# An encoder trunk on eight cores: the order of stages over three sequences, and where the S5 tables are made

## The edit

The program becomes two loops over the sequences. The first runs norm, u and heads of all three; the second runs S5 output, output projection and FFN of each. Gated heads, transposed u and (for sequences 1 and 2) chunk sums of each sequence go to DRAM and come back in the second loop; the store and reload of the FFN's normed input, and the saved copy of the constant tables, are gone. There is no setup stage: the small S5 tables are computed on VectorE between the first 18 tiles of norm 0, the rotary angles on GpSimd there, the far tables in u 0 and in the first head's slots of sequence 0, the sum tables in the slots of its other heads. The taps' matmuls stand at eight places in u 0 and head 0, the transposes of the sum tables in norm 1, and the chunk sums of sequence 0 in u 1. Each complex product of the tables has three real products instead of four, in eight pieces instead of four. The scan of sequence 0 is spread over the heads of sequences 1 and 2; the scans of 1 and 2 stay in the FFNs.

```diff
+SIDE = (0, 1) + tuple(range(10, 20))
+
+
+def scan_ops(s, hh, n):
+    if s == 1:
+        if hh == 0:
+            return 1 if n >= 5 and n % 2 == 1 else 0
+        if hh == 1:
+            return 1 if n in SIDE else 0
+        if hh == 2:
+            return 0 if n not in SIDE else 1 if n < 16 else 2
+        if hh == 3:
+            return 2 if n in SIDE else 0
+        return 2 if n >= 10 else 0
+    if s == 2:
+        if hh == 0:
+            return 1 if n >= 5 and n % 2 == 1 else 0
+        if hh == 1:
+            return 1 if n in SIDE else 0
+        return 4 if hh == 2 and n in SIDE else 0
+    return 0
+
...
+SUM0_AT = {6: (0, 1, 2), 7: (3, 4, 5), 8: (6, 7, 8), 9: (9, 10, 11), 10: (12, 13, 14), 11: (15,)}
+FAR_U = {12: 0}
+FAR_M = {5: 1, 7: 2}
+FAR_H = {3: 3, 7: 4, 11: 5, 15: 6, 19: 7}
...
-    h2_d = nc.dram_tensor("h2_s", [128, 16384], BF16).ap()
-    mixr_d = nc.dram_tensor("mixr_s", [128, 8192], BF16).ap()
-    ub_d = nc.dram_tensor("ub_s", [128, 8192], BF16).ap()
-    sx_d = nc.dram_tensor("sx_s", [128, 8192], F32).ap()
-    cst_d = nc.dram_tensor("cst_s", [128, 4608], F32).ap()
+    mixr_d = [nc.dram_tensor("mixr%d_s" % i, [128, 8192], BF16).ap() for i in range(NSEQ)]
+    ub_d = [nc.dram_tensor("ub%d_s" % i, [128, 8192], BF16).ap() for i in range(NSEQ)]
+    sx_d = [None] + [nc.dram_tensor("sx%d_s" % i, [128, 8192], F32).ap() for i in range(1, NSEQ)]
...
                 sp_heads(sync, s)
-                if s > 0:
-                    sp_ffn(sync, s - 1)
+            for s in range(NSEQ):
                 sp_s5out(sync, s)
                 sp_outproj(sync, s)
-            sp_ffn(sync, NSEQ - 1)
+                sp_ffn(sync, s)
             for i in (13, 14, 15):
...
+            if s < NSEQ - 1:
+                sync.wait_ge(*st_ub[s])
...
+                load_wv(sync, s + 1)
+                sync.wait_ge(*g_rot[s, 3, 0, 3])
+                load_wu(sync, s + 1)
+                sync.wait_ge(*p_kv[s, 3, 6])
+                load_nmix(sync, s + 1)
+                store_mixr(sync, s)
+
+        def store_mixr(sync, s):
+            sync.wait_ge(*g_mixr[s, 3, 3])
+            sync.dma_start(out=mixr_d[s], in_=mixT[:, 0:4, :].rearrange("p k t -> p (k t)")).then_inc(*st_mixr(s))
 
         def sp_s5out(sync, s):
...
+        def pool_norm(gpsimd, s):
+            angles = pool_angles(gpsimd)
+            for i in range(0 if s == 0 else AHEAD, 16):
+                rstd(gpsimd, a_ss[s, i], g_rs(s, i), 0, i)
+                if s == 0:
+                    if 1 <= i < 13:
+                        h, part = divmod(i - 1, 3)
+                        if part == 0:
+                            convert_in(gpsimd, cv_h[h](0), unit_g(h), 1024 + h * 128, 128)
+                        elif part == 1:
+                            convert_in(gpsimd, cv_h[h](1), unit_q(1, h), 512 + h * 128, 128)
+                        else:
+                            convert_in(gpsimd, cv_h[h](2), unit_q(0, h), h * 128, 128)
+                    next(angles, None)
+            if s == 0:
...
+        def pool_angles(gpsimd):
+            def step(inst, *key):
+                inst.then_inc(*c_rope(*(key or (c_rope.n,))))
+                gpsimd.wait_ge(c_rope.sem, c_rope.n)
+
+            step(gpsimd.iota(out=ta, pattern=[[1, 2048]], base=0, channel_multiplier=0, allow_small_or_imprecise_dtypes=True))
+            yield
+            gpsimd.wait_ge(*c_act["invf"])
+            step(gpsimd.tensor_scalar(out=ta, in0=ta, scalar1=invf[:, 0:1], scalar2=1.0 / TWO_PI, op0=ALU.mult, op1=ALU.mult))
+            yield
+            step(gpsimd.tensor_single_scalar(out=tb_, in_=ta, scalar=0.25, op=ALU.add))
+            yield
+            for x, name in ((ta, "sin_arg"), (tb_, "cos_arg")):
+                step(gpsimd.tensor_single_scalar(out=t2_, in_=x, scalar=MAGIC, op=ALU.add))
+                yield
+                step(gpsimd.tensor_single_scalar(out=t2_, in_=t2_, scalar=MAGIC, op=ALU.subtract))
+                yield
+                step(gpsimd.tensor_tensor(out=x[:, 0:1024], in0=x[:, 0:1024], in1=t2_[:, 0:1024], op=ALU.subtract))
+                yield
+                step(gpsimd.tensor_tensor(out=x[:, 1024:2048], in0=x[:, 1024:2048], in1=t2_[:, 1024:2048], op=ALU.subtract), name)
+                yield
...
         def dve_program(vector):
-            dve_rope_tables(vector)
-            dve_s5_tables(vector)
-            dve_s5_weights(vector)
+            far.append(dve_far(vector))
+            dve_idents(vector)
             for s in range(NSEQ):
                 dve_norm(vector, s)
                 dve_u(vector, s)
                 dve_heads(vector, s)
-                if s > 0:
-                    dve_ffn(vector, s - 1)
+            for s in range(NSEQ):
                 dve_s5out(vector, s)
                 dve_outproj(vector, s)
-            dve_ffn(vector, NSEQ - 1)
...
+                gs = slice(q * 4, q * 4 + 4)
+                cs, cr, ci = (x[:, gs, :].unsqueeze(2).to_broadcast([128, 4, 16, 16]) for x in (Cs_, Cr_, Ci_))
+                er, ed, es = (x[:, gs, :].unsqueeze(3).to_broadcast([128, 4, 16, 16]) for x in EC)
+                tt(p0, cs, er, ALU.mult)
+                yield
+                tt(p1, ci, es, ALU.mult)
+                yield
                 if q >= 2:
+                tt(out[:, 0, :], prodD[0], prodD[1], ALU.subtract, "C", q, 0)
+                yield
+                tt(p1, cr, ed, ALU.mult)
+                yield
+                ops.scalar_tensor_tensor(out=out[:, 1, :], in0=prodD[0], scalar=-1.0, in1=prodD[1], op0=ALU.mult, op1=ALU.subtract).then_inc(*c_far("C", q, 1))
+                vector.wait_ge(c_far.sem, c_far.n)
+                yield
+
...
+            small = dve_s5_tables(vector)
             for i in range(18):
...
-                    done = SUMS_BY[i]
+                    next(small, None)
+                    next(small, None)
+                if s == 1 and i < 16 and i % 2 == 1:
+                    vector.wait_ge(*p_sT[i])
...
+                if s == 2 and 2 <= i < 14:
+                    scan_next(vector, 1)
...
-                    if s == 0:
-                        for m in range(m, m + SCAN_AT[hh][n]):
-                            scan_step(vector, s, 0, m // 4, m % 4)
-                            m += 1
+                    if s == 0 and hh == 0:
+                        for _ in range(2 if n % 4 == 1 else 1):
+                            next(far[0], None)
+                        if n == 19:
+                            for _ in far[0]:
+                                pass
+                            vector.wait_ge(*p_tap[31])
+                    if s == 0 and hh > 0 and (n in SIDE or n == 9):
+                        next(sums, None)
+                    scan_next(vector, scan_ops(s, hh, n))
+            if s == 0:
+                for _ in sums:
...
         def pe_program(tensor):
-            pe_setup(tensor)
             for s in range(NSEQ):
                 pe_norm(tensor, s)
                 pe_u(tensor, s)
                 pe_heads(tensor, s)
-                if s > 0:
-                    pe_ffn(tensor, s - 1)
+            for s in range(NSEQ):
                 pe_s5out(tensor, s)
                 pe_outproj(tensor, s)
-            pe_ffn(tensor, NSEQ - 1)
-
-        def pe_setup(tensor):
-            tensor.wait_ge(*c_dve["lag0"])
-            for g in range(32):
-                q, gl = divmod(g, 8)
-                if gl == 0:
-                    tensor.wait_ge(*c_dve["C", q, 1])
+                pe_ffn(tensor, s)
+
+        def pe_taps(tensor, q):
+            if q == 0:
+                tensor.wait_ge(*c_far["lag0"])
+            tensor.wait_ge(*c_far["C", q, 1])
...
-                if s == 0 and i in (8, 14):
-                    pe_sums(tensor, 2 if i == 8 else 3)
+                if s == 1 and i < 16:
+                    pe_sums(tensor, i)
...
+                if s == 1:
+                    for b in SUM0_AT.get(t, ()):
+                        pe_sum(tensor, 0, b)
+                if t0 <= t < t0 + 4:
+                    transposes(t - t0)
+                if s == 0 and t in FAR_U:
+                    pe_taps(tensor, FAR_U[t])
```

More of the change, by code:

```diff
@@ L247, in emit @@
[L247 to L263, removed]
@@ L272, in emit @@
-        t3_ = prod[0]
+        nd = M.alloc(384 * 4, F32)
+        nidx = M.alloc(1024, F32)
+        assert M.top <= MBASE + 16 * 1024
+        tapst = [at(8 + 4 * i, 4 * 496 * 2, BF16, "p (g m) -> p g m", g=4) for i in range(2)]
+        ta, tb_, t2_ = (at(kb, 8192, F32) for kb in (48, 56, 64))
+        FC = [at(48 + 8 * i, 8192, F32, "p (r m) -> p r m", r=2) for i in range(2)]
+        stgC = [at(64 + 4 * i, 4096, BF16, "p (r m) -> p r m", r=2) for i in range(2)]
+        BDr = [at(72 + 2 * i, 2048, F32, "p (g c) -> p g c", g=32) for i in range(2)]
@@ new lines, in emit @@
+        BDi = [at(76 + 2 * i, 2048, F32, "p (g c) -> p g c", g=32) for i in range(2)]
```

(210 more changed lines are left out.)

668 lines of the change are left out of this document (293 added, 375 removed).

## The computation

```python
D_MODEL = 1024; SEQ = 2048; RET_HEADS = 4; RET_CHUNK = 128
SSM_GROUPS = 32; SSM_GROUP = 16; SSM_STATE = 64; D_FF = 2816
# 8 prompt and 16 sample sequences of (2048, 1024), f32

def _retention_one_direction(q, k, v, log_gamma, strict):
    ...
    scores = jnp.einsum('bhncd,bhnmd->bhncm', qc, kc) * inner_decay[None, :, None]
    inner = jnp.einsum('bhncm,bhnme->bhnce', scores, vc)
    kv = jnp.einsum('bhncd,bhnce->nbhde', kc * zeta[None, :, None, :, None], vc)
    _, r_prev = lax.scan(step, jnp.zeros((b, h, dh, dh), jnp.float32), kv)   # chunk_decay * r + kv_n
    cross = jnp.einsum('bhncd,nbhde->bhnce', qc, r_prev) * xi[None, :, None, :, None]
    return (inner + cross).reshape(b, h, l, dh)

def _retention(q, k, v, g, gn_gain):
    # rotary on q and k; both directions; each head normed
    o = o.reshape(b, l, RET_WIDTH) * gn_gain.astype(jnp.float32)
    return (jax.nn.silu(g.astype(jnp.float32)) * o).astype(q.dtype)

def _s5(u, lam_re, lam_im, log_dt, b_re, b_im, c_re, c_im, d_skip, glu_w, glu_b):
    y = d_skip.astype(jnp.float32) * uf
    for d in range(2):                       # both directions
        ...
        bu_r = jnp.einsum('blgc,gnc->blgn', ug, bbr)
        bu_i = jnp.einsum('blgc,gnc->blgn', ug, bbi)
        _, _, xr, xi = lax.associative_scan(_complex_scan_combine, (a_r, a_i, bu_r, bu_i),
                                            axis=1, reverse=(d == 1))
        yd = (jnp.einsum('blgn,gcn->blgc', xr, c_re[d].astype(jnp.float32))
              - jnp.einsum('blgn,gcn->blgc', xi, c_im[d].astype(jnp.float32)))
        y = y + yd.reshape(bsz, l, SSM_WIDTH)
    y = jax.nn.gelu(y)
    gate = jax.nn.sigmoid(y @ glu_w.astype(jnp.float32) + glu_b.astype(jnp.float32))
    return (y * gate).astype(u.dtype)

def _conv_ffn(h, w_up, conv_w, conv_b, w_down):
    z = h @ w_up
    zp = jnp.pad(z, ((0, 0), (1, 1), (0, 0)))
    z = zp[:, :-2] * conv_w[0] + zp[:, 1:-1] * conv_w[1] + zp[:, 2:] * conv_w[2] + conv_b
    val, gate = jnp.split(z, 2, axis=-1)
    return (jax.nn.gelu(gate) * val) @ w_down

def _trunk(x, ...):
    h = _rms_norm(x, norm_mix[i])
    q, k, v, g, u = jnp.split(h @ w_in[i], [512, 1024, 1536, 2048], axis=-1)
    x = x + jnp.concatenate([_retention(q, k, v, g, ...), _s5(u, ...)], axis=-1) @ w_out[i]
    x = x + _conv_ffn(_rms_norm(x, norm_ffn[i]), w_up[i], conv_w[i], conv_b[i], w_down[i])
    return _rms_norm(x, norm_final)
```

## The kernel as it stood

| what | value |
|---|---|
| time, median of 3 runs | 2763.59 us (2758.0 to 2863.74) |
| span of the profiled execution (slowest core) | 2766.0 us |
| spans of the eight cores | 2749.8 to 2766.0 us |
| TensorE busy | 2427.2 us (88%) |
| VectorE busy | 1819.5 us (66%) |
| ScalarE busy | 1275.8 us (46%) |
| GpSimd busy | 875.1 us (32%) |
| weight load of TensorE (overlaps) | 1210.1 us (44%) |
| chain that ended last | TensorE 72%, VectorE 12%, issue 5%, ScalarE 5%, DMA 4% |
| L1885 (FFN up-projection matmuls) | 915.0 us busy, 381 ns each |
| L1866 (FFN down-projection matmuls) | 454.7 us busy, 379 ns each |
| L1685 (q, k, g projection matmuls) | 282.2 us busy, 396 ns each |

### One profiled run, no edit

One profiled execution on the slowest core, in us unless ns is written; L12 is line 12 of the kernel. 1 busy time (PEld: TensorE's weight loads), 2 busy tenths in 40 slices (PEclk: granted clock), 3 DMA queues, 4 the chain that ended last, 5 costly groups with the idle time before them and its releaser, 6 DMA issues.

```text
span 2766.0 us, 39639 instructions; the slowest of 8 cores (2749.8 to 2766.0 us)
## 1 busy us (share of the span) xinstructions
PE 2427.2 (88%) x12712; PEld 1210.1 (44%) x12936; DVE 1819.5 (66%) x2337; ACT 1275.8 (46%) x1929; POOL 875.1 (32%) x975
## 2 busy tenths in 40 slices
PE   0677676697987999999997987999999999999998
PEld 0344333444544444444544544444444544444443
DVE  6984999345455796697556455886797456754762
ACT  2353344645456552354355366552454355532541
POOL 4011456222066332233122066332232022322330
PEclk9999998687999999999998998999999999999999
DMA  9446564577464722423687402722423674323212
GB/s 137 113 140 160 92 79 56 175 223 229 162 83 121 236 77 77 168 77 122 215 295 251 160 24 96 236 77 84 160 77 137 229 251 140 127 71 113 77 46 99
DMA packets 126056, 379.68 MB, mean 137 GB/s; under 512 B 20928, under 2 KB 59456, under 8 KB 110016
## 3 DMA queue, kind: packets, MB, share of 16 engines
q1 hardware_dynamic: 86320, 343.07, 37.1%
q0 software_dynamic: 39536, 34.07, 9.3%
HBM read 311.32 MB, written 119.26 MB: 156 GB/s over the span
## 4 chain that ended last, share of the span: by engine, by line
PE 72%; DVE 12%; issue 5%; ACT 5%; DMA 4%; POOL 0%; DVEq 0%; SPq 0%; ACTq 0%; POOLq 0%; another core or an unknown queue 0%
PE ph L1885 31%; PE ph L1866 16%; PE ph L1824 5%; PE ph L1685 5%; PE ph L1628 3%; PE ph L1593 2%; ACT big L940 2%; PE ph L1807 1%; DVE big L1267 1%; DMA x_s<-big 1%; DMA y<-big 1%; DMA big<-wU_s 1%; DVE big L1379 1%; DVE big L1211 1%; DVE big L1419 1%
## 5 line engine op out<-in xcount | busy, mean ns | idle before, releaser
L1885 PE MATMUL ph<-big 128*128 128x512 bf16 x4139 | 915.0, 381 | 17.6 <-DMA big<-wU_s 10.3
L1885 PEld LDWEIGHTS ph<-big 128*128 128x128 bf16 x4224 | 414.4, 98 | 517.1 <-issue 23.9
L1866 PE MATMUL ph<-big 128*128 128x512 bf16 x2070 | 454.7, 379 | 2.2
L1504 DVE SCALAR_TENSOR_TENSOR big<-ph,big 128x1023 f32<-128x1023 f32 x264 | 338.3, 1281 | 129.8 <-ACT big L1059 71.6
L1866 PEld LDWEIGHTS ph<-big 128*128 128x128 bf16 x2112 | 206.6, 98 | 249.4 <-issue 0.4
L1685 PE MATMUL ph<-big 128*128 128x512 bf16 x1119 | 282.2, 396 | 17.4 <-DVE big L1360 15.4
L795 POOL TENSOR_TENSOR big<-big 128x1023 bf16<-128x1023 f32 x66 | 155.7, 2360 | 319.8 <-ACT big L1034 319.8
L718 POOL TENSOR_SCALAR big<-big 128x1 f32<-128x1 f32 x144 | 54.1, 376 | 618.4 <-ACT big L1041 376.3
L759 POOL TENSOR_TENSOR big<-big 128x512 bf16<-128x512 f32 x96 | 129.3, 1347 | 315.7 <-DVE big L1360 315.2
L1041 ACT ACTIVATE big<-big 128x1024 bf16<-128x1024 f32 x48 | 50.7, 1057 | 352.0 <-DVE big L1487 351.8
L1824 PE MATMUL ph<-big 128*128 128x512 bf16 x747 | 185.1, 402 | 4.9 <-DVE big L1439 2.4
(11 more groups left out here) (194 smaller groups left out, 3471.9 us busy)
## 6 DMA issues: line engine op xcount, KB each, us to landing
big<-wU_s SPq DMA_DIRECT2D x66, 1024.0 KB, 4.9
big<-x SPq DMA_DIRECT2D x96, 512.0 KB, 7.2
x_s<-big SPq DMA_DIRECT2D x48, 512.0 KB, 4.4
big<-x_s SPq DMA_DIRECT2D x48, 512.0 KB, 3.4
y<-big SPq DMA_DIRECT2D x48, 512.0 KB, 2.8
big<-wD_s SPq DMA_DIRECT2D x3, 5632.0 KB, 25.1
big<-s5sum_s SPq DMA_DIRECT2D x6, 2048.0 KB, 14.5
big<-s5far_s SPq DMA_DIRECT2D x6, 2048.0 KB, 13.1
```

The source lines that it names most:

```text
L1504: vector.scalar_tensor_tensor(out=A_[:, vg, p + 1:p + 1 + n], in0=z[:, 0:n], scalar=cw[:, ch, 0:1], in1=A_[:, vg, p + 1:p + 1 + n], op0=AL ...
L1866: inst = tensor.matmul(pbf(down_bank(i) + hf), lhsT=lhsT, rhs=wdn[:, c, hf * 512:(hf + 1) * 512], start=c == 0, stop=c == NCT - 1)
L1885: inst = tensor.matmul(ph[u % 2 * 2 + vg][:, hf * 512:(hf + 1) * 512], lhsT=wup[n % NWU][:, kt, vg, (c % 2) * 128:(c % 2 + 1) * 128], rhs= ...
```

## A guess before measuring

The prediction took TensorE, busy in 88% of the span, to bound nearly the whole kernel except its beginning. Two rounds and a tail 2222, first piece 365 and additions 50 gave 2637 us; predicted 2640, range 2590 to 2705.

## Timing with the edit

Change in run time: +2.6%.

The changed kernel took 2835 us (2834.52 and 2835.58 us) beside 2762 us before; the ratio is 1.0264, with a 95% interval from 1.0239 to 1.0289. The profiled execution took 2834.52 us; the slowest core's span is 2833.0 us. The forecast was 2640.

What follows compares the result with a forecast made beforehand.

Steps and rivals of the forecast that it cites:

- S5 output, output projection and FFN cost the same in the new order: Second loop: these stages, 578 us in the tail before, were carried over unchanged within 2222 us for two rounds and tail.
- TensorE's start-up wait of 94 us goes away: Kernel start: TensorE waited 94 us for the first S5 tables; the new first piece counted some 25 us until the first matmul.
- The first sequence's norm, u and heads take 365 us, tables included: Sequence 0 with table work: put at 365 us, from steady 244, some 25 until the first matmul, and the tables; before, 544.
- VectorE's free half: First piece: VectorE has half of its time free, beside tables estimated at some 150 us.
- a saving of 25 us: First piece: 25 us of VectorE's some 150 us of table work counted as moved to GpSimd.
- 30 us extra for sum tables, chunk sums and scan in sequences 1 and 2, and 20 before the first S5 output: Additions to the rest: 30 us for this work, 20 for far tables loading ahead of S5 output 0; 50 together.
- a steady 244 us: Norm, u and heads of one steady round: what remains of its 822 us, taken as 244 us.
- The strongest way to no gain: Casts, GpSimd angles, chained VectorE steps delay norm 0 tiles; scan makes heads 1 VectorE-bound: first piece 430, additions 90, 2742 us.

## Review

### Why the prediction was wrong

I forecast 2640 us with 2590 to 2705; it came to 2835, the other way. The main cause of the loss is the place of one kind of copy: in the norm of sequence 1, ScalarE and VectorE copy the sum tables that TensorE transposed behind a tile before they may start on the next tile. Without them, the norm's first steps run two tiles ahead of TensorE; with the copies in front they cannot, and the engines take turns. That norm took 137 us. With only these copies moved two tiles later it took 58, and the kernel went from 2835 to 2755 us, 0.9976 of the kernel before.

- *S5 output, output projection and FFN cost the same in the new order.* Right: 574 us for each of the last two, 578 for the last one before. Splitting the program into two loops by itself neither won nor lost there.
- *TensorE's start-up wait of 94 us goes away.* Right as a mechanism; TensorE's first transposes start at 25 us. But in the 145 us behind them TensorE waited another 45 us for normed tiles of sequence 0.
- *The first sequence's norm, u and heads take 365 us, tables included.* This term was mis-sized: they took 461, only 54 less than the 515 with the whole setup stage before (by subtraction I had given that piece 544, so 29 us of it lay in later stages). I added up busy time and took VectorE's free half as usable. Two things are shown to stand against it. GpSimd's rotary angles held VectorE's small operations (33 products of 128x32 took 23.6 us, 6.3 with the angles on VectorE); with the angles on VectorE besides the moved copies the kernel gained another 18 to 19 us. I had booked their move to GpSimd as a saving of 25 us. And in head 0 the taps' matmuls were placed right where their table is finished, so TensorE waited 5 us, then VectorE 9 us, in turns; with the taps two slots later, besides the moved copies, the kernel gained 28 us. The table arithmetic was not free filling either: with three quarters of the far tables' operations and of the sum tables' products left out, 47 us less of VectorE, two runs gained 34 us and a third 10.
- *30 us extra for sum tables, chunk sums and scan in sequences 1 and 2, and 20 before the first S5 output.* This is the step that failed: with a steady 244 us for norm, u and heads of each of the two sequences that made 538 us, and it took 650. The sum covered some work for the sum tables (their 128 transposes are 14 us of TensorE, their 16 copies 14 us of ScalarE and VectorE) and put at nothing where the copies stand in two in-order queues; 80 us hang on that alone. The scan adds to it: it took 125 us of VectorE in sequences 1 and 2. With its operations on 960 and 1024 columns cut to 64, 51 us less of VectorE, and the copies moved, the kernel gained another 14 us.
- *The strongest way to no gain* was put at 2742 us, by per-tile waits in norm 0 and a VectorE-bound heads 1. Both were there in part, but a serial chain in norm 1 was not among my rivals; without it the time was near that figure (2755).

The three repairs together (copies, angles, taps) gave 2712 us, 0.9782 of the kernel before (0.9725 to 0.9839), and make up 123 of the 195 us between forecast and result. The other 72 are not settled. Part is likely table arithmetic and the scan. TensorE also still waited 50 us for normed tiles of sequence 0 with the angles on VectorE, 23 of them before its first work. And part may be the passage from the last slots of the heads into the next norm, which no run took apart.

The Trainium skill, "PSUM — Partial Sum Buffer", section "Engine vs sequencer instructions", calls the queues of ScalarE, VectorE and GpSimd strict FIFO. The trace agrees: with a copy in front that waited 12.47 us, a square that needed only its loaded tile did not start.

### What to carry to other kernels

When work is slipped into a pipelined loop, ask for each new instruction which iteration's result it waits for, and whether it stands in an in-order queue ahead of the first step of a later iteration. It should lag behind by as many iterations as the loop looks ahead; 16 copies at the wrong lag cost 80 us here, though they are 14 us of work. A free half of an engine's time is not free if the filler hands its product to another engine in the same slot, or if GpSimd works beside small VectorE operations: price such filling by what an undisturbed stage grows, not by busy time.

### What the runs showed of the hardware

Long GpSimd operations on SBUF held VectorE's small ones more than I expected: 128x32 products took 191 ns with the angles off GpSimd, 715 ns on average beside them, and four of them 5.30 us around one GpSimd operation of 5.41 us. GpSimd was also slow on the angles themselves: five of its six operations with a scalar on 128x2048 took 5.4 us each and one 2.0, where VectorE took 1.2 to 1.3 us for each. And the clock went with the idle time: with TensorE busy 55% of norm 1 the granted clock was 0.69 and a v matmul took 600 ns on average; with the copies moved it was busy 83%, the clock 0.89 and the matmul 390 ns.
